# A hybrid SSD, attention and mixture-of-experts layer: the first sixteen expert-weight loads issued from the end of attention on, over a re-ordered arena

### What is the reference?

```python
h = rms_norm(x, g_mix); proj = h @ w_in                       # z, xbc, dt, q_lat, kv_lat, k_rope, gates
y_ssd = ssd_branch(...) @ w_ssd_out
y_mla = mla_branch(...) @ w_mla_out
g = sigmoid(gate_logits)
merged = g[..., :d] * y_ssd + g[..., d:] * y_mla
x = x + merged @ w_o
h2 = rms_norm(x, g_ffn)
# moe: top 4 of 32 by h2 @ w_router, gates = softmax of the four logits; for each expert e:
gu = xb @ w_gate_up[e] + b_gate_up[e]                          # 1024 x 2048
act = glu * sigmoid(1.702 * glu) * (lin + 1)                   # both halves of gu clamped
y = act @ w_down[e] + b_down[e]                                # 1024 x 1024
x = x + sum over a token's experts of gate * y
```

### Which lines change?

The arena is carved in another order: the buffers that are dead when attention is done come first and the four that are still read later (`hT`, `gate`, `zs`, `y`) last, so that the ten slots of `raw_more` cover only the former. On SyncE, all front loads but the last two are issued as before. Then, when attention's last product (`O5`) is done, slots 6 to 15 of the ring are loaded; then the last two front loads (of w_o); then slots 0 to 5, each when the last front product that reads it is done, in the order 3, 4, 5, 0, 1, 2. Buffer sizes, sums and the order of work on the other engines stay.

```diff
-        hT_, hT_at = carve(2048)
         lat_, _ = carve(TT * LAT)
         xc_, xc_at = carve(XC * TOKENS)
         q_, _ = carve(TT * AH * QK)
         kv_, _ = carve(TT * AH * 256)
-        gate_, _ = carve(TT * 2 * D)
-        zs_, zs_at = carve(TT * D)
         cb_, _ = carve(4 * P)
         A_, A = carve(8228)
         lm_, lm_at = carve(2048)
+        btok, _ = carve(2 * P)
+        assert at[0] >= (RING - RAW) * SLOT
+        hT_, hT_at = carve(2048)
+        gate_, _ = carve(TT * 2 * D)
+        zs_, zs_at = carve(TT * D)
         y_, y_at = carve(2048)
-        btok, _ = carve(2 * P)
...
-            for n, (name, k0, kk, c0, cols, _) in enumerate(FRONT_SLOTS):
+            def front_load(n):
+
+                name, k0, kk, c0, cols, _ = FRONT_SLOTS[n]
                 if n >= RAW:
                     sp_.wait_ge(filled, INDEX[FRONT_SLOTS[n - RAW][5]] + 1)
...
-            sp_.wait_ge(filled, INDEX["wo3"] + 1)
-            for n in range(RING):
+            for n in range(NF - 2):
+                front_load(n)
+            sp_.wait_ge(filled, INDEX["O5"] + 1)
+            for n in range(RAW, RING):
                 load_slot(0, n)
+            for n in range(NF - 2, NF):
+                front_load(n)
+            for m in range(NF - RAW, NF):
+                sp_.wait_ge(filled, INDEX[FRONT_SLOTS[m][5]] + 1)
+                load_slot(0, m % RAW)
             sp_.wait_ge(routed, 1)
```

### What did one profiled run look like?

How to read it: one execution, slowest core, us unless ns; L and a number is a source line. 1 busy time by engine, 2 the same in 40 slices (tenths; PEclk the granted TensorE clock), 3 DMA queues, 4 the chain that set the end, 5 groups by cost and what they waited for, 6 DMA issues and landing times.

```text
span 1305.2 us, 14442 instructions
## 1 busy us (share of the span) xinstructions
PE 1212.9 (93%) x5127; PEld 478.3 (37%) x5127; DVE 376.4 (29%) x789; ACT 221.3 (17%) x465; POOL 54.0 (4%) x52
## 2 busy tenths in 40 slices
PE   7999989999789999999999899988999999999886
PEld 4854457554333333332223223222322332232221
DVE  1521753221343222322222222322222232222222
ACT  1213125211221121021112101101110120011011
POOL 1001750000000000000000000000000000000000
PEclk9999999999889999999999999999999999999999
DMA  8435330211599999999999999999999999999995
GB/s 294 170 128 193 106 120 24 106 65 65 207 426 426 426 425 427 427 427 427 427 427 428 427 427 428 427 427 427 428 427 427 427 427 427 427 428 426 428 426 218
DMA packets 78091, 445.38 MB, mean 341 GB/s; under 512 B 8656, under 2 KB 11088, under 8 KB 28912
## 3 DMA queue, kind: packets, MB, share of 16 engines
q1 hardware_dynamic: 75568, 443.64, 82.0%
q10 hardware_dynamic: 2496, 1.39, 0.4%
HBM read 443.96 MB, written 1.05 MB: 341 GB/s over the span
## 4 chain that ended last, share of the span: by engine, by line
PE 39%; SPq 36%; DMA 19%; issue 3%; DVE 2%; ACT 0%; DVEq 0%
SPq L404 36%; PE bank L1193 16%; DMA raw<-in_w_gate_up 12%; PE bank L1468 8%; DMA raw_more<-in_w_gate_up 6%; PE bank L1490 3%; PE bank L1216 3%; PE bank L1513 1%; PE bank L1454 1%; PE bank L1375 1%; PE bank L1305 1%; PE bank L1285 1%; PE bank L1499 0%; DVE arena L904 0%; PE bank L1374 0%
## 5 line engine op out<-in xcount | busy, mean ns | idle before, releaser
L1468 PE MATMUL bank<-raw_more,x_ 128*64 128x512 f32 x1264 | 302.8, 604 | 18.4 <-DMA raw_more<-in_w_gate_up 17.3
L1193 PE MATMUL bank<-raw,arena 128*128 128x512 f32 (+2 forms) x516 | 215.5, 577 | 3.0 <-DVE arena L862 1.0
L1468 PE MATMUL bank<-raw,x_ 128*64 128x512 f32 x784 | 186.5, 605 | 14.2 <-DMA raw<-in_w_gate_up 13.6
L1490 PE MATMUL bank<-raw_more,mid 128*64 128x512 f32 x656 | 156.8, 607 | 22.1 <-DMA raw_more<-in_w_down 18.7
L1098 DVE TENSOR_TENSOR resid<-bank,resid 128x512 f32<-128x512 f32 x136 | 87.5, 685 | 220.6 <-PE bank L1513 214.6
L1468 PEld LDWEIGHTS bank<-raw_more,x_ 128*64 128x64 f32 x1264 | 77.9, 136 | 185.9 <-issue 112.8
L1193 PEld LDWEIGHTS bank<-raw,arena 128*128 128x128 f32 x516 | 97.3, 190 | 115.0 <-issue 103.8
L1115 DVE TENSOR_TENSOR gu<-bank,bgu 128x512 f32<-128x512 f32 x64 | 44.2, 691 | 201.7 <-PE bank L1499 201.7
L1468 PEld LDWEIGHTS bank<-raw,x_ 128*64 128x64 f32 x784 | 50.2, 137 | 124.9 <-issue 76.7
L723 ACT ACTIVATE sg<-gu 128x256 f32<-128x256 f32 x64 | 26.6, 415 | 406.6 <-DVE gu L1118 406.6
L1490 PEld LDWEIGHTS bank<-raw_more,mid 128*64 128x64 f32 x656 | 43.1, 137 | 132.8 <-issue 88.6
(11 more groups left out here) (260 smaller groups left out, 714.9 us busy)
## 6 DMA issues: line engine op xcount, KB each, us to landing
raw_more<-in_w_gate_up SPq DMA_DIRECT2D x158, 1024.0 KB, 26.6
raw<-in_w_gate_up SPq DMA_DIRECT2D x98, 1024.0 KB, 26.1
raw_more<-in_w_down SPq DMA_DIRECT2D x82, 1024.0 KB, 26.6
raw<-in_w_down SPq DMA_DIRECT2D x46, 1024.0 KB, 26.1
raw<-in_w_in SPq DMA_DIRECT2D x18, 1024.0 KB, 5.8
raw<-in_w_ssd_out SPq DMA_DIRECT2D x4, 1024.0 KB, 6.1
raw<-in_w_mla_out SPq DMA_DIRECT2D x4, 1024.0 KB, 6.1
raw<-in_w_o SPq DMA_DIRECT2D x4, 1024.0 KB, 7.1
```

The source lines that it names most:

```text
L1193: ins = pe.matmul(o[:, 0:width], src[:, k, P * t:P * t + P], front_slot(s)[:, kk, c0:c0 + width], start=(k == 0), stop=(k == total - 1))
L1468: ins = pe.matmul(pgu[hf][CAP * part:CAP * part + CAP, :], xT[:, k, i, :], w[:, a:a + 512], start=(k == 0), stop=(k == KD - 1))
L1490: ins = pe.matmul(psy[CAP * s:CAP * s + CAP, :], actT[:, k, :], w[:, a:a + 512], start=(k == 0), stop=(k == KD - 1))
```

### What were the times without the change?

| | |
|---|---|
| time, median of 3 runs | 1310.77 us (1310.68 to 1311.71) |
| the profiled execution: its own time | 1306.88 us |
| the profiled execution: span | 1305.2 us |
| PE busy | 1212.9 us (93%) |
| DVE busy | 376.4 us (29%) |
| ACT busy | 221.3 us (17%) |
| moved by DMA | 445.38 MB, mean 341 GB/s |
| chain that ended last | PE 39%, SP's queue 36%, DMA 19% |

### What was predicted before the run?

The expert stage was taken as bound by the expert-weight stream at 427 GB/s, 2.46 us a load. Load 20 moving at 387.7 instead of 392.3 us gains 4.6 us, tail unchanged: 1306.1 us, range 1303.5 to 1308.9.

### What happened to the run time?

Run time stayed within half a per cent, down by 0.37%.

The changed kernel took 1304.65 us (median of 14 runs, 1300.63 to 1310.04) against 1309.82 us for the kernel before (14 runs, 1306.31 to 1311.71). The ratio is 0.9963, 95% interval 0.9949 to 0.9977, which is 4.8 us (3.0 to 6.7). The profiled execution took 1302.61 us, with a span of 1300.8 us.

The account below looks back on a forecast made before the run.

Parts of the forecast that it names:

- the prediction's sum: Start of load 20 in the expert stream: 392.3 us before, 387.7 us after the change, a gain of 4.6 us.
- That sixteen loads of 39 us would bring only some 4.6 us: Expert stream: the ring is full until TensorE frees slots, so the gain is 4.6 us, not the loads' 39 us.
- That load 20 would be bounded by the slot's release: Ring refill: slots after the first come free only from 382.53 us; load 20 is issued at 385.85 us at the earliest.
- The idle queue ahead of load 20: SyncE's queue between loads 16 to 19, through by about 381.4 us, and load 20, moving at 387.7: some 6 us.
- the forecast's own terms: Loads 16 to 19: issue from 369.51 us, first byte about 1.8 us later, 2.46 us a load.
- run unbroken from there: Expert stream from load 20 on: slots come free faster than 2.46 us each, so no break to the end.
- That the early loads would make no wait in the output projections: Last two w_o loads land by about 316 us; the product reading them starts near 327.4 us, so no new wait.
- The way to a slower kernel that was named: Writes slow the two output projections' 55 us by a fifth: routing 11 us later, about 1317 us; slower: chance 0.04.
- That the tail was unchanged: End of the kernel, behind the expert stream: the change adds or saves nothing there.

### Why was the prediction right?

**The main cause.** The expert weights stream through one queue at 427 GB/s to the end, so what counts is when that stream starts to run without a break. Load 20 (counted from 0), the fifth load that refills a slot of the ring, decides when. The old order got to it about 6 us after its slot was free, by the prediction's sum; an idle queue would still have needed 1.8 us to begin, which leaves 4.6. The changed order issues it as soon as TensorE frees the slot. By the traces that is the whole gain. With only two of the sixteen loads issued early the kernel took 1306.03 against 1308.85 us (ratio 0.9967, 0.9952 to 0.9983), and the last matmul that waits for a load moved by 5.3 us, against 5.5 us with all sixteen and 3.8 us in a second execution with all sixteen. With one early load it moved by 2.95 us, a little over one load's 2.46 us. The times alone do not separate these cases: all sixteen measured 0.9963 and, in a second set, 0.9947 (0.9929 to 0.9965), one measured 0.9973 (0.9959 to 0.9987).

**That sixteen loads of 39 us would bring only some 4.6 us** held. Of the sixteen, fourteen (34.4 us of transfer) left the stretch behind 343 us. The full ring then left the queue idle from about 348 to 371.7 us and from 383 to 386.5 us, 27.2 us together. Another 2.7 us went into transfers below full rate: four loads in the 11.3 us to 383 us, 1.5 us more than four times 2.46, and 366 instead of 427 GB/s over the 8.5 us behind 386.5, 1.2 us. That leaves 4.5 us, within 1 us of the 5.4 us read at the end of the stream.

**That load 20 would be bounded by the slot's release** held, and this release is the new limit. In three executions of the changed order (two plain, one with six matmuls more ahead of the first turn) load 20 was issued 43.52, 45.17 and 47.23 us after the w_o products, and the last waiting matmul came 889.99, 890.00 and 890.06 us behind that issue. In the kernel before, the same six matmuls delayed the issue by 5.0 us, the last waiting matmul by 1.0 us and the time not measurably (ratio 1.0001, 0.9987 to 1.0015).

**Sizes that were off.** The idle queue ahead of load 20 was put at 6 us and was 3.5: loads 16 to 19 took 11.3 us, from 371.7 to 383 us, which is 371 GB/s instead of 427 (they were to be through by about 381.4 us, or 381.2 by the forecast's own terms), and load 20's slot came free 0.9 us earlier in that execution. Load 20 moved near 386.5 us instead of 387.7. The stream was said to run unbroken from there; it first ran at 366 GB/s, which cost 1.2 us. That these errors offset each other in the sum is luck. So is the moment at which the slot came free: in the second execution load 20 was issued 45.17 us after the w_o products, later than the 44.52 us of the kernel before, and the gain in the trace was 3.8 instead of 5.5 us. The forecast time was also counted from 1310.77 us, the median of three runs; fourteen runs gave 1309.82 us, and that is 1.0 of the 1.5 us between the forecast of 1306.1 us and the measured 1304.65. The Trainium skill, in DMA: Bandwidth & Descriptors, section Bandwidth, states, for transfers issued from GpSimd, 341 GB/s at 1 MB and 425 GB/s at 16 MB; the trace, whose loads SyncE issues, agrees in kind, with 371 GB/s where at most four loads were queued and 427 GB/s from 515 us on.

**That the early loads would make no wait in the output projections** held. The queue moved 406 GB/s during the attention projection's matmuls instead of 77, and these matmuls, 64 in the trace, took 27.73 us in both kernels (stretch, length, busy us of PE, PEld, DVE, ACT, POOL, PEclk, DMA share, GB/s; the kernel before, then after):

```profile
283.00:310.60 27.60, 27.60 (x65) 12.25 (x66) 4.14 (x6) 0.00 (x0) 0.00 (x0) 1.00 0.22 77
```

```profile
283.10:310.70 27.60, 27.60 (x65) 12.24 (x66) 4.14 (x6) 0.00 (x0) 0.00 (x0) 1.00 0.98 406
```

The way to a slower kernel that was named, matmuls slowed by the loads' writes, thus did not come about: both rows hold the same 65 matmul records in 27.60 us. The last w_o load landed by 316.3 us, before the 327 us at which its product starts, and the w_o products took 27.73 us in both kernels too.

**That the tail was unchanged** held for its work, not for its time: the last pair of down products took 6.45 instead of 5.35 us in the profiled executions. The change is not the reason, as the same pair took 6.29 us with the loads in their old order over the new arena.

**The arena's order** is not shown to cost or bring anything by itself. Alone it measured 0.9984 (0.9972 to 0.9995) and, in a second set, 1.0007 (0.9994 to 1.0020), and its two traces have the last waiting matmul at 938.70 and 939.05 us from the w_o products, as the kernel before (938.99). It was not needed for the gain either: two early loads over the old order gave 0.9974 (0.9960 to 0.9988) and moved the last waiting matmul by 4.8 us. By the kernel's own sizes the old order has room for five, slots 7 to 11, over the buffers `lat`, `xc`, `q` and `kv`.

### What carries over to other kernels?

A prefetch into a full ring was worth, here, only the shortest of the times between when the slot of a refill is free and when the queue reaches that refill. It is not the first refill that sets it: by the prediction's sum the old queue could have moved load 16 at 371.3 us and came to it at 382.5, some 11 us later, but for load 20 the difference was 4.6 us, and that was the gain. Two loads of 1 MB filled it, and by the traces fourteen more bought nothing. Before making room for a deeper prefetch, read both times from the trace for each of the first refills. Once the gap is filled, the work ahead of the release that sets it is on the critical path: what delayed load 20's issue by 1.65 and by 3.7 us here delayed the end of the stream by as much, where the kernel before lost 1.0 us of 5.0.

### What was not expected?

One kernel's executions spread more than the change is worth: 1300.63 to 1310.04 us for the changed kernel. The largest part seen lies ahead of the expert stage: the add of the last w_o product started at 341.40 and at 347.41 us in two executions of the changed kernel. Of these 6.0 us, 2.9 and 1.6 came in two stretches with a lower granted clock in the second execution: 0.56 on average from 191 to 202 us, against 0.81 from 189 to 198 us in the first, and 0.83 from 234 to 244.2 us, against 1.00 from 230 to 238 us. The other 1.5 us came in the first projections at a granted clock of 1.00 in both, and their cause stays open. Another part lies between the w_o products and the first expert matmul, in the same code: 368.01 - 341.40 = 26.6 us in the first execution of the changed kernel and 366.02 - 342.48 = 23.5 us in that with two early loads. The difference is the granted clock after TensorE's wait for the norm. The router's product and a product further on in the gathers, in the kernel after and then in the kernel with two early loads (TensorE's timeline):

```profile
349.99 5.50 PE L1442 MATMUL bank<-mid,wrouter 128*32 128x256 f32 x16 [0.69 <-ACT mid L750]
...
365.31 0.63 PE L1464 MATMUL bank<-pick,h2lo 128*128 128x256 f32 x2
```

```profile
350.72 3.64 PE L1442 MATMUL bank<-mid,wrouter 128*32 128x256 f32 x16 [0.69 <-ACT mid L750]
...
365.13 0.40 PE L1464 MATMUL bank<-pick,h2lo 128*128 128x256 f32 x2
```

The mean granted clock of the 26 us from 341 us (after) and 342 us (two early loads) was 0.68 and 0.87 of full speed, a mix of 1.2 and 2.4 GHz. A third part lies between the first expert matmuls and the first turn. The product of the down biases with the gates, in the first execution of the changed kernel and then in the second (TensorE's timeline):

```profile
378.87 1.98 PE L1529 MATMUL bank<-bdown,gatesT 32*128 32x512 f32 x4 [1.38 <-DVE resid L1108]
```

```profile
384.90 3.65 PE L1529 MATMUL bank<-bdown,gatesT 32*128 32x512 f32 x4 [1.38 <-DVE resid L1108]
```

The granted clock was 1.00 from 379 to 381 us in the first and 0.50 from 387 to 389 us in the second. These 1.67 us are the whole difference in load 20's issue (43.52 and 45.17 us after the w_o products), as the stretch ahead took 26.6 us in both. In the changed kernel it shows one for one in the last waiting matmul, 933.51 and 935.17 us. With the loads in their old order the stream covers such differences: over the new arena load 20 was issued 42.02 and 45.14 us after the w_o products in two executions, and the last waiting matmul came at 938.70 and 939.05 us. The Trainium skill, in TensorE: Matmul & The Clock Gate, section What's actually happening, states that the point at which the clock rises differs between runs of one kernel; the traces agree: the gathers, 361.33 to 368.01 us in the first execution of the changed kernel and 368.06 to 374.05 us in the second, reach the full clock some 5.7 and some 3.1 us after their start.
